# Expert stage of a hybrid encoder: raw-weight products after every unit instead of after every second unit

## The reference, cut to the stage of the change

Attention, gated linear attention and a last gate stand around it. Here tokens (1024 of a sample, 256 of a prompt) go through a mixture of 16 experts; each expert picks its own tokens: 128 of the sample and 32 of the prompt.

## Time and profile before

| | |
|---|---|
| median of 3 runs | 2272.51 us (2272.26 to 2275.35) |
| profiled execution, its own time | 2272.51 us |
| its span in the profile | 2270.9 us |
| mean granted TensorE clock | 0.958 |
| PE busy | 2052.8 us (90%) |
| weight load (PEld) busy | 1589.2 us (70%) |
| DVE busy | 1319.1 us (58%) |
| ACT busy | 976.7 us (43%) |
| DMA, mean over the span | 155 GB/s |

### The profile page before, as it was taken

How to read it: one execution, slowest core, us unless ns; L and a number is a source line. 1 busy time by engine, 2 the same in 40 slices (tenths; PEclk the granted TensorE clock), 3 DMA queues, 4 the chain that set the end, 5 groups by cost and what they waited for, 6 DMA issues and landing times. The chain is left out here.

```text
span 2270.9 us, 32516 instructions
## 1 busy us (share of the span) xinstructions
PE 2052.8 (90%) x13312; PEld 1589.2 (70%) x13312; DVE 1319.1 (58%) x1715; ACT 976.7 (43%) x1198; POOL 257.6 (11%) x262
## 2 busy tenths in 40 slices
PE   7995996999999999779999389999999999999997
PEld 7995883555677877568888256677677677667586
DVE  5203554444259578454566657676767676767365
ACT  5211213555344243243333145554555554545464
POOL 1112210000000000000000001122111122211000
PEclk9997997999999999989999689999999999999999
DMA  4212311111142231363331568888888788886221
GB/s 174 101 47 88 110 66 33 22 24 21 31 132 82 81 115 60 107 218 113 113 109 68 200 226 281 279 277 298 292 285 285 269 283 279 297 287 234 58 93 65
DMA packets 146673, 352.15 MB, mean 155 GB/s; under 512 B 22976, under 2 KB 72256, under 8 KB 145120
## 3 DMA queue, kind: packets, MB, share of 16 engines
q1 hardware_dynamic: 126608, 286.25, 36.4%
q0 software_dynamic: 19920, 63.84, 9.0%
HBM read 295.57 MB, written 54.44 MB: 154 GB/s over the span
## 5 line engine op out<-in xcount | busy, mean ns | idle before, releaser
L2283 DVE TENSOR_TENSOR e_low_back<-e_raw_back,e_high 128x2048 fp32r<-128x2048 f32 x106 | 238.7, 2287 | 56.0 <-PE ps L2234 49.6
L2283 DVE TENSOR_TENSOR e_low_front<-e_raw_front,e_high 128x2048 fp32r<-128x2048 f32 x90 | 202.8, 2288 | 70.0 <-PE ps L2234 65.4
L2250 ACT ACTIVATE e_high<-e_raw_back 128x2048 fp32r<-128x2048 f32 x106 | 196.4, 1907 | 0.0
L2202 PE MATMUL ps<-e_high,e_x_hi 128*128 128x512 f32 x512 | 173.1, 409 | 0.0
L2250 ACT ACTIVATE e_high<-e_raw_front 128x2048 fp32r<-128x2048 f32 x90 | 167.3, 1907 | 0.0
L2202 PE MATMUL ps<-e_high,e_x_lo 128*128 128x512 f32 x512 | 163.8, 391 | 0.0
L903 DVE TENSOR_REDUCE a_nmax<-ps 128x1 f32<-128x1024 f32 (+1 forms) x80 | 85.2, 1065 | 118.3 <-PE ps L847 118.3
L158 PE MATMUL ps<-act_hi,w_hi 128*128 128x512 f32 (+1 forms) x384 | 143.8, 374 | 6.3 <-DVE w_lo L315 4.3
L878 PE MATMUL ps<-a_p,v_ones 128*128 128x512 f32 (+1 forms) x288 | 140.5, 570 | 0.0
L159 PE MATMUL ps<-act_lo,w_hi 128*128 128x512 f32 (+1 forms) x384 | 138.1, 360 | 0.0
L160 PE MATMUL ps<-act_hi,w_lo 128*128 128x512 f32 (+1 forms) x384 | 137.9, 359 | 0.0
(11 more groups left out here) (325 smaller groups left out, 4755.2 us busy)
## 6 DMA issues: line engine op xcount, KB each, us to landing
e_raw_back<-in_w_up_e SPq DMA_DIRECT2D x42, 1024.0 KB, 5.0
e_raw_front<-in_w_gate_e SPq DMA_DIRECT2D x34, 1024.0 KB
e_raw_front<-in_w_down_e SPq DMA_DIRECT2D x34, 1024.0 KB
e_raw_back<-in_w_down_e SPq DMA_DIRECT2D x30, 1024.0 KB, 4.9
e_raw_back<-in_w_gate_e SPq DMA_DIRECT2D x30, 1024.0 KB, 7.3
e_raw_front<-in_w_up_e SPq DMA_DIRECT2D x22, 1024.0 KB
w_raw<-fm_scratch SPq DMA_DIRECT2D x80, 128.0 KB, 2.4
w_raw<-in_w_blk SPq DMA_DIRECT2D x16, 512.0 KB, 4.8
```

The lines of the kernel that those rows point to most:

```text
L2202: return pe.matmul(ps[:, bank + c, :], s[:, k, :], w[:, kk, c * 512:(c + 1) * 512], start=(k == 0 and term == 0), stop=(k == KT - 1 and te ...
L2250: act.activation(ring.high_unit(n), ring.raw_unit(n), ACT.Copy).then_inc(S["high"], 1)
L2283: dve.tensor_tensor(ring.low_unit(n), ring.raw_unit(n), ring.high_unit(n).bitcast(F32), ALU.subtract).then_inc(S["low"], 1)
```

```diff
             for e in range(E):
                 for u in range(U):
                     sample(e, u, 0)
-                    sample(e, u, 1)
                     if u == UP:
                         turn_p("p", e, 0)
+                    sample(e, u, 1)
                     if u == DOWN - 1:
                         hidden(e, 0)
                         turn("h", e, 0)
                         hidden(e, 1)
-                    if u % 2:
-                        for n in (U * e + u + LEAD - 1, U * e + u + LEAD):
-                            if n < U * E:
-                                prompts(n)
-                        if u == UP - 1:
-                            hidden_p(e)
-                        for n in (U * e + u + LEAD - 1, U * e + u + LEAD):
-                            split(n)
+                    n = U * e + u + LEAD
+                    if n < U * E:
+                        prompts(n)
+                    if u == UP - 1:
+                        hidden_p(e)
+                    split(n)
                     if u == GATE:
                         if e:
                             put(e - 1)
```

## The result

| | before | after |
|---|---|---|
| median | 2273.93 us (2272.26 to 2275.55, 4 runs) | 2307.37 us (2306.31 to 2309.84, 4 runs) |
| profiled execution's span | 2270.9 us | 2308.2 us |
| PE busy | 2052.8 us (90%) | 2092.3 us (91%) |
| PEld busy | 1589.2 us (70%) | 1574.4 us (68%) |
| DVE busy | 1319.1 us (58%) | 1324.2 us (57%) |

What follows compares the result with a forecast made beforehand. The prediction took TensorE to bound the expert stage. Its terms, 60 + 18 - 16 = 62 us less a little overlap, gave 2331 us, 8 times in 10 within 2303 to 2348.

Steps and rivals of the forecast that it cites:

- Direction: Whole kernel: the change makes it slower, chance 0.93, against 0.05 for faster and 0.02 for the same.
- A visit's price: Expert stage, TensorE: each added visit costs about 0.62 us besides its matmuls; 96 more cost 60 us.
- The chain at unit 7: Around unit 7: 0.73 us of small matmuls leaves cover, hidden half some 0.4 us late; 18 us over 16 experts.
- The gain at the transposes of x: Second transposes of x wait for one VectorE low half fewer; 16.2 us of waiting goes.
- The prediction's rival: Visits: the 0.41 us is pipeline tail, not paid again; only 16.2 us waiting goes, about 2256 us; faster had chance 0.05.

## Why the change is slower, and where the prediction was right and wrong

Cause: TensorE bounds the expert stage, and the change makes it turn to the raw-weight products 12 times per expert instead of 6. A visit is one such stretch of small matmuls between the full-size ones. The 96 added visits cost 35 us as such, some 0.26 to 0.45 us each; another 18 us come from the work at unit 7 that a wait had covered, and 19 us of waiting by the transposes of x are saved: 34.3 us more in the stage. The dearest of the added visits is the one ahead of unit 7. Its 16 small matmuls (0.86 us) had run while TensorE had to wait anyway for the chain over VectorE that ends at unit 8; the chain is as long as before (2.08 us from the start of the visit ahead of unit 8 to that unit in both traces), so that they now come on top. Units 6 and 7 together went from 8.274 to 9.862 us, 25.4 us over 16 experts, of a stage that grew by 34.3 us. With that one visit merged back into the next the kernel took 2286.2 us instead of 2307.37 (before: 2273.93).

- **Direction: right; time: near the low end of the range.** Forecast were 2331 us and 2303 to 2348; measured, 2307.37. The added sum was 62 us where 33 were measured. The kinds of cost and gain were forecast right, and one term was too large by 25 us.
- **A visit's price: the term that was mis-sized.** The prediction gave each added visit 0.62 us: 0.41 us of idle time before the next weight load, 0.09 us of late start, 0.12 us at the first pair after it; 60 us in all. Two units with nothing else on the way went from 7.527 to 7.973 us, 0.446 us for one visit more. With visits of 8 small matmuls added to those of 16 and 32, they hold TensorE for 0.57, 1.00 and 1.86 us: 54 ns a matmul and 0.14 us fixed. The idle time before the next load is 0.41 us in each, because the small loads run ahead: 8 take 0.16 us where their matmuls need 0.43, and 16 take 0.59 us where theirs need 0.86. So 0.27 us of the 0.41 is work, not cost. The Trainium skill (TensorEngine Tiling (Array Packing), Key Properties) says that "Changing tiling mode (not just tile) drains the TensorE". The trace agrees that such a change costs time, 0.14 us a visit of fixed time besides the late start, less than the 0.41 us of idle time; that this time is a drain no run here shows. The Trainium skill (TensorE: Matmul & The Clock Gate, Step-by-step: what each phase is for) says that weight loads can be pulled ahead of matmuls in flight. The trace agrees, with 0.16 us of loads for 0.43 us of matmuls.
- **A slower pace after a visit: not foreseen.** 0.14 + 0.09 + 0.11 us are 0.34 us. The same was measured, 0.347 us a visit in units 2 and 3, when each visit of four units was cut in two on top of the change (2332.95 us). The change itself cost 0.446 us there, 0.10 us more: all full-size matmuls between two visits now start some 0.232 us apart, where before only the first four or five after a visit did and the others 0.227. Why is open; it was not tried.
- **A visit beside transposes is cheaper: not foreseen.** In units 8 to 11 an added visit comes right ahead of transposes and costs 0.26 to 0.27 us: units 8 and 9 went from 8.293 to 8.550 us, and units 10 and 11 take 8.277 us where they took 8.007 with the splits dealt out singly and the visits left in pairs, so that the transposes of x did not wait there either. That the transposes behind the visit make it cheaper was not tried by itself.
- **The chain at unit 7: right in kind and size.** Forecast, beside the visit's own price, was 18 us: 0.73 us of small matmuls leaving the cover and the first hidden half 0.4 us late. Measured: 25.4 - 16 x 0.446 = 18.3 us, if this visit by itself costs what one did in units 2 and 3. The first part was 0.86 us (16 x 54 ns): the forecast took the 45 ns between loads, not the 54 between matmuls. The second, for which the forecast showed no row, is 0.31 us in the mean: with the splits of ScalarE and VectorE back in pairs and TensorE's order kept, unit 7 took 5.500 us instead of 5.807, and the kernel 2305.39 us. One part was forecast too small and the other too large, so that the close fit of the sum is in part luck.
- **The gain at the transposes of x: right.** Forecast -16 us, from their idle time before VectorE had read the bank; measured -19 us. With the splits dealt out singly and TensorE's order of before, the wait went too and unit 10 fell by 1.21 us, 19 us in all. The cause of the wait is thus the second low half ahead of the read, and no visit ahead of the transposes is needed to be rid of it.

The sum as measured, in us: visits in units 0 to 5, 16 x (0.392 + 0.446 + 0.408) = 19.9; in 8 to 11, 16 x 0.257 + 15 x 0.27 = 8.2; units 6 and 7, 25.4; the wait of x, 15 x (8.007 - 9.287) = -19.2; together 34.3 us. All visits priced alone are 19.9 + 8.2 + 16 x 0.446 = 35 us where 60 were forecast, 25 of the 28 us by which the sum of 62 was too large; the other 3 are the larger gain at the transposes.

The prediction's rival was that the 0.41 us of idle time is not paid again by a shorter visit, so that only the wait of x goes (2256 us). It was right on most of the 0.41 us and wrong on the outcome: the rest of a visit's price and the uncovered visit outweigh it.

## What to carry to other kernels

Price a switch between two kinds of matmuls by the distance between starts at two lengths of the same visit, and not by the idle time between the weight loads: the matmuls already loaded are still running. Before small work is spread evenly, look at which piece of it already fills a wait; taking that piece out of its cover cost its full length here (0.86 us each time), and pairing just that one again gave back 21 us of 33. Order on the filling engines can be tuned apart from TensorE's: the splits dealt out singly with TensorE's visits left in pairs ran at 0.9954 of before (0.994 to 0.9968), although they made unit 7 longer.

## What the runs showed of the hardware

Small matmuls of four column groups (128 x 32 weights, 256 columns, f32) take 54 ns each, start to start in the mean, in visits of 8, 16 and 32, with 0.14 us fixed per visit. They start in fours, some 7 ns apart, and a four follows the last after 216 ns. The first full-size matmul after such a visit takes 0.34 us to the next instead of 0.227, and the pace stays near 0.232 us for the next four or five, after the change for all until the next visit; a granted clock of 1.00, the upper level, stands over those stretches in both traces, so that it is not the clock.
